# A gated delta rule on one core: where the two broadcasts of a head pair stand among the products

## What was changed

The broadcast of the decay sums moves from ahead of the products of k with q to behind them, next to the broadcast of the betas. The waits move along: the first group of products now waits for its own bank alone, and what the broadcast of decay sums waits for (ScalarE's exponential of the pair before, or for pair 0 the root of the norms) is waited for behind those products. Matmuls, operands and banks are the same.

```diff
             def pair(pr):
                 if pr:
-                    pe.wait_ge(s["pair_act"], l * 8 + pr * 2 - 1)
+                    pe.wait_ge(s["pair_dve"], d0 + (pr - 1) * PAIR_DVE + 5)
                 else:
                     pe.wait_ge(s["head_normed"], l * NORMED + 8)
-                    pe.wait_ge(s["head_std"], l * GROUPS + 5)
-                    pe.sem_inc(s["apart_pe"], 1)
-                te.matmul(ps[:, 5, :], sel[32:40, pr, :], decay_sum[32:40, :], start=True, stop=True)
-                if pr:
-                    pe.wait_ge(s["pair_dve"], d0 + (pr - 1) * PAIR_DVE + 5)
-                    pe.sem_inc(s["apart_pe"], 1)
+                pe.sem_inc(s["apart_pe"], 1)
                 for c in range(NCH):
                     for b in (0, 64):
                         te.matmul(ps[b:b + 64, 4, c * CH:(c + 1) * CH], kT[b:b + 64, pr, c * CH:(c + 1) * CH],
                                   qT[b:b + 64, pr, c * CH:(c + 1) * CH], start=True, stop=True)
                 if pr:
+                    pe.wait_ge(s["pair_act"], l * 8 + pr * 2 - 1)
                     pe.wait_ge(s["pair_dve"], d0 + (pr - 1) * PAIR_DVE + 7)
                 else:
                     pe.wait_ge(s["head_normed"], l * NORMED + 10)
+                    pe.wait_ge(s["head_std"], l * GROUPS + 5)
+                    pe.sem_inc(s["apart_pe"], 1)
+                te.matmul(ps[:, 5, :], sel[32:40, pr, :], decay_sum[32:40, :], start=True, stop=True)
                 te.matmul(ps[:, 6, :], sel[0:8, pr, :], decay_sum[0:8, :], start=True, stop=True)
                 for c in range(NCH):
```

## The computation

```python
gam = jnp.cumsum(log_g, axis=-1)
decay = jnp.exp(jnp.where(incl, gam[..., :, None] - gam[..., None, :], -jnp.inf))
kk = jnp.einsum('bhnid,bhnjd->bhnij', k, k)
lower = jnp.where(strict, beta[..., :, None] * kk * decay, 0.0)
...
p_intra = jnp.einsum('bhnid,bhnjd->bhnij', q, k) * decay
q_dec = q * jnp.exp(gam)[..., None]
```

## Baseline

| what | value |
|---|---|
| median of 3 runs | 3129.9 us (3127.15 to 3130.28) |
| profiled execution, its own time | 3125.57 us |
| its span | 3123.7 us |
| mean granted clock of TensorE | 0.978 |
| PE busy | 2991.2 us, 96% of the span |
| DVE, ACT, POOL busy | 38%, 36%, 27% |
| chain that ended last | PE 88%, DVE 5%, ACT 3% |
| waits of PE for other engines, 1380 to 1440 us (the first layer's pairs) | one, 3.6 us, ahead of L1003, for POOL's L1168 |
| instructions of L915 and of L927 | 16 matmul records each in the whole run: 2 for each of 8 pairs |
| idle time of PE's weight loads ahead of L921 | 6.1 us in 8 pairs, no releaser ("issue") |

### Its profile

How to read it: one execution, slowest core, us unless ns; L and a number is a source line. 1 busy time by engine, 2 the same in 40 slices (tenths; PEclk the granted TensorE clock), 3 DMA queues, 4 the chain that set the end, 5 groups by cost and what they waited for, 6 DMA issues and landing times.

```text
span 3123.7 us, 48423 instructions
## 1 busy us (share of the span) xinstructions
PE 2991.2 (96%) x19944; PEld 2431.6 (78%) x19944; DVE 1177.5 (38%) x1489; ACT 1110.6 (36%) x1302; POOL 829.4 (27%) x312
## 2 busy tenths in 40 slices
PE   7999999979999999999999999999999999999997
PEld 4776677648788888878778888788888878788886
DVE  3535444442232324344353223423233444532215
ACT  3434434412233324543233323333335541233323
POOL 3112112230110164427001035101353335000153
PEclk9999999969999999999999999999999999999998
DMA  4111111112222233210112233222342100122232
GB/s 170 41 61 54 41 41 55 54 41 95 83 94 100 99 138 117 82 55 5 49 68 98 94 108 138 80 97 100 112 140 98 69 29 29 55 78 97 94 134 108
DMA packets 36102, 257.63 MB, mean 82 GB/s; under 512 B 4032, under 2 KB 4080, under 8 KB 5872
## 3 DMA queue, kind: packets, MB, share of 16 engines
q1 hardware_dynamic: 34416, 249.65, 22.2%
q0 software_dynamic: 1536, 5.83, 0.6%
HBM read 253.30 MB, written 2.16 MB: 82 GB/s over the span
## 4 chain that ended last, share of the span: by engine, by line
PE 88%; DVE 5%; ACT 3%; issue 2%; POOL 2%; DMA 0%; ACTq 0%; DVEq 0%; SPq 0%; POOLq 0%
PE ps L2180 47%; PE ps L1693 6%; PE ps L1648 5%; PE ps L1685 4%; PE ps L2314 3%; PE ps L2363 3%; PE ps L1748 2%; PE ps L1017 2%; PE ps L1737 2%; PE ps L2225 2%; PE ps L1003 1%; POOL wl L1315 1%; PE ps L1703 1%; DVE wl L2003 1%; ACT wh L1892 1%
## 5 line engine op out<-in xcount | busy, mean ns | idle before, releaser
L1315 POOL TENSOR_TENSOR wl<-raw,wh 128x2048 fp32r<-128x2048 f32 x114 | 523.6, 4593 | 811.1 <-ACT wh L1892 810.7
L2180 PE MATMUL ps<-xh,wh 128*128 128x512 f32 x1584 | 623.4, 394 | 7.7 <-DVE wl L2003 4.8
L2180 PE MATMUL ps<-xl,wh 128*128 128x512 f32 x1584 | 617.9, 390 | 0.0
L2180 PE MATMUL ps<-xh,wl 128*128 128x512 f32 x1584 | 617.7, 390 | 0.0
L1892 ACT ACTIVATE wh<-raw 128x2048 fp32r<-128x2048 f32 x224 | 427.4, 1908 | 387.4 <-PE ps L2180 309.7
L2003 DVE TENSOR_TENSOR wl<-raw,wh 128x2048 fp32r<-128x2048 f32 x112 | 285.7, 2551 | 585.7 <-ACT wh L1892 562.1
L1857 POOL TENSOR_TENSOR hl<-hf,hh 128x1024 f32 x44 | 105.7, 2403 | 972.0 <-ACT hh L1902 972.0
L2180 PEld LDWEIGHTS ps<-xh,wh 128*128 128x128 f32 x1584 | 297.7, 188 | 75.0 <-DVE wl L2003 6.5
L2180 PEld LDWEIGHTS ps<-xh,wl 128*128 128x128 f32 x1584 | 298.0, 188 | 62.3
L2180 PEld LDWEIGHTS ps<-xl,wh 128*128 128x128 f32 x1584 | 298.1, 188 | 60.6
L2180 PE MATMUL ps<-hh,wh 128*128 128x512 f32 x704 | 276.9, 393 | 1.6 <-POOL wl L1315 1.2
(11 more groups left out here) (364 smaller groups left out, 4760.6 us busy)
## 6 DMA issues: line engine op xcount, KB each, us to landing
raw<-stream SPq DMA_DIRECT2D x232, 1024.0 KB, 4.8
btw<-bias_rows POOLq DMA_DIRECT2D x2, 1536.0 KB, 9.0
x<-x_in SPq DMA_DIRECT2D x1, 2048.0 KB, 8.8
out<-x SPq DMA_DIRECT2D x4, 512.0 KB, 2.6
sgp<-sg POOLq DMA_DIRECT2D x2, 640.0 KB, 4.1
cst<-consts SPq DMA_DIRECT2D x1, 1092.0 KB, 12.8
c<-bias_consts SPq DMA_DIRECT2D x1, 1024.0 KB, 16.5
bt<-bias_rows POOLq DMA_DIRECT2D x2, 512.0 KB, 9.2
```

The lines of the kernel that those rows point to most:

```text
L1315: nc.gpsimd.tensor_tensor(wl[:, p, :], raw[:, p, :], wh[:, p, :].bitcast(F32), ALU.subtract).then_inc(s["chunk_lo"], 1)
L2180: mm = te.matmul(dst, wslice(w, k), r(k), start=(start and m == 0), stop=(stop and m == len(steps) - 1))
```

## On the chip

Run time stayed within half a per cent, down by 0.24%.

| | before | after |
|---|---|---|
| median of 10 runs each | 3130.51 us | 3120.84 us |
| lowest, highest | 3124.59, 3133.40 | 3117.35, 3129.47 |
| ratio, 95% interval | | 0.9976 (0.9967 to 0.9985) |
| profiled execution, its time | 3125.57 us | 3121.43 us |
| its span | 3123.7 us | 3119.5 us |

The kernel is 0.24% faster by the ratio, between 0.15% and 0.33%, which is 4.7 to 10.3 us. The medians differ by 9.7 us, or 0.31%; the ratio's own centre of 0.24% is 7.5 us.

What follows compares the result with a forecast made beforehand. TensorE was taken to bound the stretch of pairs; neighbouring broadcasts would save 0.8 to 1.6 us over eight pairs, taken as 1 us because projection to products may take some back, giving 3129.0 us, between 3125.5 and 3132.0.

Steps and rivals of the forecast that it cites:

- TensorE bounds the stretch: From first to last pair TensorE waits for no other engine; its only wait, 3.6 us, comes behind the last pair.
- no moved wait bites: In the pairs: masked scores' bank is free 0.68 us after DVE's step ends at 1392.14; ScalarE's wait comes 1 us later.
- one pair's 1.05, 1.08, 1.05 and 1.08 us stay: Broadcast, products, broadcast, products keep their times, 4.26 us a pair; only which shapes follow each other changes.
- two broadcasts of one shape as neighbours save 0.1 to 0.2 us a pair: In each pair, the next weight load may be made beneath the first broadcast; eight pairs give 0.8 to 1.6 us.
- products right behind a projection tile might cost more, up to 0.4 us a pair: Strongest slower case: first load hidden worse than by the 8-row broadcast; 8 pairs cost 3 us, time 3133 us.

## Looking back

### Why the prediction was wrong

The main cause: the two broadcasts of a pair, once they are neighbours, run in TensorE at the same time, because one contracts partitions 32 to 39 and the other 0 to 7. Two that took 1.05 us each take 1.06 together, so a pair costs 3.22 us instead of 4.26, and the pairs of both layers 8.1 us less on the path that ends last. Two kernels that read a constant mask in place of the betas show that the rows decide. With the second broadcast on partitions 32 to 39 as well, the kernel took 3130.73 us and a pair 4.07; with it on partitions 0 to 7, 3120.86 us and a pair 3.22.

The Trainium skill states this in "TensorE: Matmul & The Clock Gate", section "The mechanism" of the part on packing small matmuls: matmuls on different row groups of 32 overlap, with starts about 4 ns apart. This case's trace agrees on the overlap; its starts are 10 ns apart or less, at the 10 ns that its rows resolve.

- That TensorE bounds the stretch and that what its order saves in the pairs reaches the end: right. The chain of waits passes through all pairs on PE in both kernels, and the 4.07 and 4.05 us won in the two layers arrive at the first matmul behind them.
- That no moved wait bites: right. The only wait of PE from 1380 to 1440 us is the 3.6 us behind the pairs, as before, and the kernel with both broadcasts behind all waits at the front was as fast, 3118.39 us.
- That one pair's 1.05, 1.08, 1.05 and 1.08 us stay, all of them, and only the meetings of shapes differ: this is the step that failed. It took the durations of four groups as a sum that doesn't depend on which are neighbours. One of the two terms of 1.05 us goes away: without the second broadcast at all a pair took 3.20 us. The diff showed the reason, `sel[32:40]` beside `sel[0:8]`, and it was not asked which rows of the array each operand takes.
- That two broadcasts of one shape as neighbours save 0.1 to 0.2 us a pair: right in itself. On the same rows, where they didn't overlap, the pair took 4.07 us, 0.19 less than 4.26, and the second broadcast's first weights were loaded while the first broadcast ran. The remaining 0.85 us of the 1.04 is overlap.
- That products right behind a projection tile might cost more, up to 0.4 us a pair: they don't. Projection to products takes 0.32 us from start to start, as projection to broadcast did. The projection tile ahead of the products takes 5.71 us in the chain instead of 5.67, 0.2 us in all; why isn't known.
- The forecast of 3129.0 us (3125.5 to 3132.0) missed 3120.84 us on the fast side. It had given 0.96 to a change within 0.2%, and the measured one is 0.24%, with 0.15% to 0.33% as its interval. A gain of about 1 us was forecast; the traces show 8.1 in the pairs.

One thing stays open. The medians differ by 9.7 us and the pairs account for 8.1; the ratio of 0.9976 would be 7.5 us, and its interval covers all three. Between the two layers' pairs, where the code is the same, the two profiled executions moved by 4.33 us against each other, in a stretch where the granted clock was 0.88 after and 0.95 before. Nothing shows that the remaining 1.6 us between the medians belongs to the change.

### What to carry to other kernels

Before summing the durations of TensorE's groups for a reordering, write down which partitions each matmul contracts: small matmuls that become neighbours can share one duration when they contract different rows, here partitions 32 to 39 and 0 to 7, while two on the same rows saved only 0.19 of 1.05 us. Where a kernel has several matmuls with few rows, put their operands on such different rows and issue them back to back. Different rows within one group of 32, such as 0 to 7 and 8 to 15, weren't tried. Look in the timeline for starts 0.01 us apart to see whether it worked, and for TensorE on the path that ends last to see whether it pays.

### What the runs showed of the hardware

- Two matmuls of 8 rows and 512 columns in f32, on partitions 32 to 39 and 0 to 7 and into different banks of PSUM, started 0.01 us apart, had their weights loaded side by side, and took 1.06 us together; on the same rows they took 1.91 us. Whether they would also overlap into the same bank wasn't tried.
- One change of shape less between groups of matmuls saved 0.15 to 0.19 us: 0.19 us for two broadcasts as neighbours on the same rows, 0.15 us for the two groups of 64x64 products as neighbours. The Trainium skill's "TensorEngine Tiling (Array Packing)", section "Key Properties", says that a change of the tiling mode drains TensorE. These savings fit that, but the traces show only their size and not a drain; part of them can be a weight load that is made earlier.
- With this kernel the granted clock differs from run to run in the same stretch of the same code (0.91 to 0.96 between 1520 and 1660 us in six profiles), and a single pair of profiles differed by 4.2 us in their spans where the pairs had gained 8.1. The gain was read from the stretch in which the code differs.
